# Neighbourhood attention with pairs of heads on the row halves, one pair of score banks and a shorter pipeline

**Profiler page.** The page is one execution under the profiler, slowest core; times in us unless marked ns, Lnnn a source line. Parts: engine busy times, 40 slices in busy tenths (PEclk is TensorE's granted clock), DMA queues, the critical chain, the costliest instruction groups (busy, mean ns, idle before and its releaser), DMA issues.

```text
span 2701.0 us, 32413 instructions
## 1 busy us (share of the span) xinstructions
PE 2584.8 (96%) x11546; PEld 2032.9 (75%) x11546; DVE 1183.5 (44%) x1634; ACT 595.4 (22%) x1116; POOL 1574.8 (58%) x1329
## 2 busy tenths in 40 slices
PE   7999988999999998998999999999999998999998
PEld 2776446888788886677788887888887776788886
DVE  4344665445433314676433323333213777533311
ACT  3222431111111102274111101111002443211100
POOL 2523014666666776533666676667776664666675
PEclk9999999999999999999999999999999999999999
DMA  6311432333233332200333333332332221323332
GB/s 231 127 41 52 143 117 93 102 93 101 87 100 93 101 101 79 80 1 24 101 95 94 100 101 102 94 100 93 101 108 85 69 65 41 94 93 101 93 106 81
DMA packets 69058, 249.07 MB, mean 92 GB/s; under 512 B 7664, under 2 KB 10224, under 8 KB 68336
## 3 DMA queue, kind: packets, MB, share of 16 engines
q1 hardware_dynamic: 63936, 232.81, 28.3%
q10 hardware_dynamic: 5040, 15.16, 1.6%
HBM read 245.85 MB, written 2.10 MB: 92 GB/s over the span
## 4 chain that ended last, share of the span: by engine, by line
PE 89%; DVE 6%; ACT 2%; issue 2%; DMA 1%; POOL 0%; SPq 0%; DVEq 0%; ACTq 0%; POOLq 0%
PE pb L386 69%; PE pb L837 3%; PE pb L781 2%; PE pb L445 2%; PE pb L796 1%; PE pb L554 1%; PE pb L740 1%; PE pb L822 1%; PE pb L805 1%; PE pb L427 1%; PE pb L484 1%; PE pb L527 1%; DVE ar L1279 1%; PE pb L594 1%; ACT tb L1141 1%
## 5 line engine op out<-in xcount | busy, mean ns | idle before, releaser
L386 PE MATMUL pb<-ar,w_hi 128*128 128x512 f32 x5600 | 1736.7, 391 | 11.5 <-DVE ar L1276 4.8
L386 PEld LDWEIGHTS pb<-ar,w_hi 128*128 128x128 f32 x5600 | 1049.0, 188 | 245.7 <-issue 13.1
L386 PE MATMUL pb<-ar,w_lo 128*128 128x512 f32 x2800 | 1090.8, 390 | 0.0
L302 POOL TENSOR_TENSOR w_lo<-raw,w_hi 128x1024 fp32r<-128x1024 f32 x396 | 990.8, 2502 | 33.1
L298 POOL TENSOR_TENSOR still<-still 128x1 f32<-128x1 f32 x396 | 81.0, 204 | 926.7 <-PE pb L386 622.9
L386 PEld LDWEIGHTS pb<-ar,w_lo 128*128 128x128 f32 x2800 | 526.2, 188 | 110.1
L299 POOL TENSOR_SCALAR w_hi<-raw 128x1024 fp32r<-128x1024 f32 x396 | 420.2, 1061 | 0.0
L1534 DVE TENSOR_TENSOR tb<-pb,nb 128x512 f32<-128x512 f32 x88 | 60.8, 691 | 417.9 <-PE pb L386 417.9
L1455 DVE SCALAR_TENSOR_TENSOR x<-pb,x 128x512 f32<-128x512 f32 x48 | 36.5, 760 | 380.8 <-PE pb L386 380.8
L1540 DVE TENSOR_TENSOR ar<-tb,ar 128x512 f32 x88 | 156.2, 1774 | 91.0 <-ACT ar L1084 91.0
L1084 ACT ACTIVATE ar<-tb 128x512 f32 x88 | 55.7, 633 | 531.2 <-DVE tb L1537 531.2
(11 more groups left out here) (197 smaller groups left out, 2303.5 us busy)
## 6 DMA issues: line engine op xcount, KB each, us to landing
raw<-wstream SPq DMA_DIRECT2D x444, 512.0 KB, 3.6
x<-xt ACTq DMA_DIRECT2D x2, 2048.0 KB, 9.1
rt<-nbias ACTq DMA_DIRECT2D x16, 192.0 KB, 2.4
tb<-dft ACTq DMA_DIRECT2D x1, 2048.0 KB, 10.9
out<-x ACTq DMA_DIRECT2D x8, 256.0 KB, 2.2
tb<-ctxt ACTq DMA_DIRECT2D x1, 1024.0 KB, 13.5
rt<-rope ACTq DMA_DIRECT2D x1, 1024.0 KB, 6.0
rt<-nmask ACTq DMA_DIRECT2D x1, 640.0 KB, 3.9
```

Source lines behind the costliest of these rows:

```text
L302: pool.tensor_tensor(w_lo[:, n % SPLIT, :], raw[:, j, :], w_hi[:, n % SPLIT, :].bitcast(F32), ALU.subtract).then_inc(s_split, 1)
L386: mm = pe.matmul(pb[:, bank, :], W[a][:, n % SPLIT, k * P:(k + 1) * P], rhs(b, k0 + k), start=(first and k == 0 and i == 0), stop=(last an ...
```

**Old kernel.**

| | before |
|---|---|
| median of 3 runs | 2706.48 us (2706.18 to 2708.1) |
| profiled execution, its own time | 2702.8 us |
| its span | 2701.0 us |
| mean granted clock of TensorE | 0.981 |
| TensorE matmuls busy | 2584.8 us (96%) |
| TensorE weight loads busy | 2032.9 us (75%) |
| VectorE busy | 1183.5 us (44%) |
| ScalarE busy | 595.4 us (22%) |
| GpSimd busy | 1574.8 us (58%) |
| share of TensorE in the chain of waits | 89% |

**Task.**

```python
def odd_mixer(h, w_qkv, rel_bias, w_out, rows):
    q, k, v = jnp.split(h @ w_qkv, 3, axis=-1)       # 16 heads of 64
    ...
    return neighbourhood_attention(q, k, v, rel_bias, rows) @ w_out

def neighbourhood_attention(q, k, v, rel_bias, rows):   # rows = 8, GRID_W = 64
    kh, kw = min(NA_KH, rows), NA_KW                    # 8 x 16 window
    ...
    s = jnp.einsum('bchd,bacwhd->bhcaw', q_r, k_win) * scale
    s = s + bias.transpose(0, 2, 1, 3)[None]
    p = jax.nn.softmax(s.reshape(bsz, h, GRID_W, kh * kw), axis=-1)
    return jnp.einsum('bhcaw,bacwhd->bchd', p.reshape(s.shape), v_win)
```

**Modification.** The unit of work becomes one pair of heads and one query block, 32 in all (w). The two heads of a pair lie on partitions 0 to 63 and 64 to 127 of the same q and k tiles; their score matmuls alternate pass by pass and write two banks, of which there is one pair instead of three single banks. The transposes have three banks instead of two. The probabilities transposed for the value product lie in one buffer of four query blocks for each head of the pair (O_PT) instead of a packed one with a zeroed block, and the value product is made for half of the tokens at a time, 5 blocks of 128 columns for each half. TensorE has 12 quarters of projections ahead of the loop instead of 9, two in each turn, at its end. The evictions of the value product come at the head of a turn of ScalarE and VectorE, and the negation of the maxima and the reciprocal of the sums act on two columns at once. The scales stay on VectorE. GpSimd adds bias and mask for two heads at a time, into ten buffers instead of six.

```diff
-        O_PT = [[ar[:, 21504 + 13 * P * (2 * b + s):21504 + 13 * P * (2 * b + s + 1)] for s in range(2)]
-                for b in range(2)]
-        O_P = [tb[:, :, :].rearrange("p a b -> p (a b)")[:, 3 * P * i:3 * P * (i + 1)] for i in range(6)]
-
-        def pt_tiles(u, part):
-
-            h, j = divmod(u, 4)
-            k0, n = chunks_of(j)[0], len(chunks_of(j))
-            first = j if j < 2 else j - 2
-            whole = O_PT[h % 2][part][:, first * P:(first + 12) * P].rearrange("p (k c) -> p k c", k=4)
-            return whole[:, k0:k0 + n, (j - first) * P:(j - first + 1) * P]
+        O_PT = [[area(21504 + 4096 * side + 2048 * s, 4, TOK) for s in range(2)] for side in range(2)]
+        O_P = [tb[:, :, :].rearrange("p a b -> p (a b)")[:, 3 * P * i:3 * P * (i + 1)] for i in range(10)]
...
-        C_BANKS = (4, 5, 3)
-        CT_BANKS = (6, 2)
+        C_BANKS = (4, 5)
+        CT_BANKS = (2, 3, 6)
...
-            def bias_mask(u):
-
-                h, j = divmod(u, 4)
+
+            def bias_mask(w):
+
+                hp, j = divmod(w, 4)
                 cs = chunks_of(j)
                 n, first, at_mask = P * len(cs), (cs[0] - j + 1) * P, BAND.index((j, cs[0])) * P
                 if j == 0:
-                    pool.wait_ge(s_nb[h % 2], 16 * (h // 2 + 1))
-                if u >= 6:
-                    pool.wait_ge(ct["t"], u - 5)
-                b0 = 256 + 384 * (h % 2) + first
-                pool.tensor_tensor(O_P[u % 6][:, 0:n], biases[:, b0:b0 + n], masks[:, at_mask:at_mask + n],
-                                   ALU.add).then_inc(ct["bm"], 1)
+                    pool.wait_ge(s_nb[hp % 2], 16 * (hp // 2 + 1))
+                if w >= 5:
+                    pool.wait_ge(ct["t"], 2 * (w - 5) + 2)
+                for side in range(2):
+                    b0 = 3 * P * side + first
+                    pool.tensor_tensor(O_P[2 * (w % 5) + side][:, 0:n], bias_buffer(hp)[:, b0:b0 + n],
+                                       masks[:, at_mask:at_mask + n], ALU.add).then_inc(ct["bm"], 1)
...
-                    for u in range(64):
-                        bias_mask(u)
-                        i = (u + 10) // 4
-                        if (u + 10) % 4 == 0 and i < groups:
+                    for w in range(32):
+                        bias_mask(w)
+                        i = 3 if w == 0 else (w + 7) // 2
+                        if (w == 0 or w % 2 == 1) and i < groups:
                             split(g0 + i, n0 + i)
...
-            def scores_c(u):
-                h, j = divmod(u, 4)
-                if u >= 3:
-                    pe.wait_ge(ct["mx"], u - 2)
-                pe.wait_ge(s_ev, TILE0["odd2_qk"] + 2 * (h // 2) + 2)
-                rows = slice(64 * (h % 2), 64 * (h % 2) + 64)
+            def scores_c(w):
+                hp, j = divmod(w, 4)
+                if w >= 1:
+                    pe.wait_ge(ct["mx"], w)
+                pe.wait_ge(s_ev, TILE0["odd2_qk"] + 2 * hp + 2)
                 lo, hi = chunks_of(j)[0], chunks_of(j)[-1] + 1
-                qq, kk = O_QK[(h // 2) % 2]
+                qq, kk = O_QK[hp % 2]
                 for i, (a, b) in enumerate(PASSES):
-                    mm = pe.matmul(pb[:, C_BANKS[u % 3], 0:(hi - lo) * P], qq[a][rows, j * P:(j + 1) * P],
-                                   kk[b][rows, lo * P:hi * P], start=(i == 0), stop=(i == 2))
-                mm.then_inc(ct["s"], 1)
-
-            def turn_c(u):
-                pe.wait_ge(ct["p"], u + 1)
-                if u >= 2:
-                    pe.wait_ge(ct["lo"], u - 1)
-                for c in range(len(chunks_of(u % 4))):
-                    mm = pe.transpose(pb[:, CT_BANKS[u % 2], c * P:(c + 1) * P], O_P[u % 6][:, c * P:(c + 1) * P],
-                                      ident)
-                mm.then_inc(ct["t"], 1)
-
-            WHOLE = [(1, 0, 4), (0, 0, 2), (2, 1, 4), (3, 2, 4)]
-
-            def values_c(n):
-
-                h, c = divmod(n, 4)
-                if c == 0:
-                    pe.wait_ge(ct["lo"], 4 * h + 4)
-                    if h >= 1:
-                        pe.wait_ge(ct["ylo"], h)
-                    if h < 2:
-                        pe.wait_ge(s_zero, 4 + 2 * h + 2)
-                k, q0, q1 = WHOLE[c]
-                for i, (a, b) in enumerate(PASSES):
-                    mm = pe.matmul(pb[:, 7, q0 * P:q1 * P], O_VY[a][:, h // 2 + 1, k * P:(k + 1) * P],
-                                   O_PT[h % 2][b][:, (3 * k + q0) * P:(3 * k + q1) * P],
-                                   start=(c == 0 and i == 0), stop=(c == 3 and i == 2))
-                if c == 3:
-                    mm.then_inc(ct["o"], 1)
+                    for side in range(2):
+                        rows = slice(64 * side, 64 * side + 64)
+                        mm = pe.matmul(pb[:, C_BANKS[side], 0:(hi - lo) * P], qq[a][rows, j * P:(j + 1) * P],
+                                       kk[b][rows, lo * P:hi * P], start=(i == 0), stop=(i == 2))
+                        if i == 2:
+                            mm.then_inc(ct["s"], 1)
+
+            def turn_c(w):
+                for side in range(2):
+                    n = 2 * w + side
+                    pe.wait_ge(ct["p"], n + 1)
+                    if n >= 3:
+                        pe.wait_ge(ct["lo"], n - 2)
+                    for c in range(len(chunks_of(w % 4))):
+                        mm = pe.transpose(pb[:, CT_BANKS[n % 3], c * P:(c + 1) * P],
+                                          O_P[2 * (w % 5) + side][:, c * P:(c + 1) * P], ident)
+                    mm.then_inc(ct["t"], 1)
+
+            HALVES = [[(1, 0, 2), (0, 0, 2), (2, 1, 2)], [(2, 2, 4), (3, 2, 4), (1, 2, 3)]]
+
+            def values_c(half, side):
+
+                hp, which = divmod(half, 2)
+                pe.wait_ge(ct["lo"], 4 * half + 2 + side + 1)
+                if side == 0 and half >= 1:
+                    pe.wait_ge(ct["ylo"], 2 * half)
+                for c, (k, q0, q1) in enumerate(HALVES[which]):
+                    o0 = 2 * P * side + (q0 - 2 * which) * P
+                    for i, (a, b) in enumerate(PASSES):
+                        mm = pe.matmul(pb[:, 7, o0:o0 + (q1 - q0) * P], O_VY[a][:, hp + 1, k * P:(k + 1) * P],
+                                       O_PT[side][b][:, k, q0 * P:q1 * P], start=(c == 0 and i == 0),
+                                       stop=(c == 2 and i == 2))
+                mm.then_inc(ct["o"], 1)
...
-            for n in range(9):
+            for n in range(12):
                 qk_piece(n)
-            for u in range(64 + 7):
-                if u < 64:
-                    scores_c(u)
-                if 3 <= u < 67:
-                    turn_c(u - 3)
-                if u + 9 < 64:
-                    qk_piece(u + 9)
-                if u >= 7:
-                    values_c(u - 7)
+            for w in range(32 + 4):
+                if w < 32:
+                    scores_c(w)
+                if 2 <= w < 34:
+                    turn_c(w - 2)
+                if w >= 4:
+                    values_c((w - 4) // 2, w % 2)
+                for n in (2 * w + 12, 2 * w + 13):
+                    if n < 64:
+                        qk_piece(n)
...
-            for u in range(64 + 7):
-                if u % 4 == 3 and (u + 5) // 4 < 16:
-                    qk_hi((u + 5) // 4)
-                if 3 <= u < 67:
-                    v = u - 3
-                    act.wait_ge(ct["t"], v + 1)
-                    if v % 4 == 0 and v >= 8:
-                        act.wait_ge(ct["o"], v // 4 - 1)
-                    if v in (0, 4):
-                        act.wait_ge(s_zero, 4 + 2 * (v // 4) + 2)
-                    cs = len(chunks_of(v % 4))
-                    act.activation(pt_tiles(v, 0), pb[:, CT_BANKS[v % 2], 0:cs * P]
-                                   .rearrange("p (a b) -> p a b", a=cs), ACT.Copy).then_inc(ct["hi"], 1)
-                if u < 64:
-                    h, j = divmod(u, 4)
-                    p = O_P[u % 6][:, 0:P * len(chunks_of(j))]
-                    act.wait_ge(ct["mx"], u + 1)
-                    act.activation(p, p, ACT.Exp, bias=tiny[:, 8 + u % 4:9 + u % 4],
-                                   accum_out=tiny[:, 12 + u % 4:13 + u % 4]).then_inc(ct["e"], 1)
-                    if j == 3 and h + 2 < 16:
-                        load_bias(h + 2)
-                if u >= 7 and (u - 7) % 4 == 3:
-                    h = (u - 7) // 4
-                    rows = slice(64 * (h % 2), 64 * (h % 2) + 64)
-                    act.wait_ge(ct["o"], h + 1)
-                    act.activation(O_VY[0][rows, h // 2, :], pb[rows, 7, :], ACT.Copy).then_inc(ct["yhi"], 1)
+            for w in range(32 + 5):
+                if w % 2 == 1 and (w + 3) // 2 < 16:
+                    qk_hi((w + 3) // 2)
+                if w >= 6 and w % 2 == 0:
+                    half = (w - 6) // 2
+                    hp, which = divmod(half, 2)
```

(121 more changed lines are left out.)

**Effect.** About level: a run takes 0.44% less time than it did.

| | before | after |
|---|---|---|
| median of 5 runs | 2706.23 us (2703.32 to 2708.1) | 2694.43 us (2693.02 to 2696.72) |
| ratio after / before | | 0.9956 (95% interval 0.9945 to 0.9967) |
| span of the profiled execution | 2701.0 us | 2693.6 us |
| TensorE matmuls busy | 2584.8 us | 2573.5 us |
| VectorE instructions | 1634 | 1586 |

The change makes the kernel faster by 0.44%, which is 11.9 us by the ratio (8.9 to 14.9 us). The forecast was 2689 us, between 2681 and 2698 us: the time lies in the range, 5 us above the likeliest value.

A forecast was written before the change was run, and what follows sets the result against it. The prediction took TensorE to set the pace in the changed stage, and VectorE at its end. Scores gain 20 us, less 2 for waits and 1 for the end: 17 us off 2706.5 gives 2689 us, between 2681 and 2698.

The forecast's parts named there:

- TensorE bounds the stage, so its time counts: In the changed attention stage, TensorE sets the pace: busy all 30 us from 2150 to 2180 us, VectorE 23.67 us.
- Half of the scores' 44.9 us goes, about 20 us net: Score matmuls of the stage: TensorE time of 44.9 us, partly overlapped with neighbours, halves, gaining about 20 us net.
- It comes from the overlap alone: Scores: both row halves run at once, six alternating matmuls of two heads taking 0.79 us, like three of one head.
- Transposes, projections and value products change nothing: TensorE's other work: transposes and projections stay; value products go from 11 to 10 blocks a head, 12 to 18 matmuls.
- VectorE fits, closely, with 2 us of waits: VectorE needs 4.6 us less about 0.15 a pair, TensorE 5.2; scales colliding with GpSimd cost 2 us of waits.
- The end of the stage, without projections, costs 1 us more: After projections run out, VectorE sets the pace; nine units become six pairs, draining in whole pairs: 1 us more.
- The other side, each pair waiting for the one before at 6.2 us: VectorE's order of evictions, row sums and scales makes pairs wait, 6.2 us instead of 5.2; near 2721 us; slower 0.04.

**Why the prediction was right, and where it was off.**

The main cause of the measured outcome is that the score products of the two heads of a pair run at the same time on the two row halves of TensorE. With both heads made to read the same row half, and the instructions otherwise the same, six score matmuls took 1.25 us instead of 0.72, the stage took 195.0 us instead of 184.8, and the kernel 2705.1 us (ratio 0.9983 to the kernel before, against 0.9956 for the change). By these ratios the overlap carries 7.3 of the 11.9 us.

The steps of the forecast follow, each with what was measured. The stage is the attention that changes; its lead runs from the first projection matmul to the first scores, its middle to the last projection matmul, its bare turns (no projections left for TensorE) to the last scores, its drain to the last value product.

- **TensorE bounds the stage, so its time counts.** Right. It was busy 155.95 of 156 us in the middle of the stage before.
- **Half of the scores' 44.9 us goes, about 20 us net.** Right in mechanism, but counted over too many pairs, and this is the term that was mis-sized. Scores now keep TensorE busy 23.4 us. A shorter score pays only in turns that TensorE paces, and those are 26 of the 32 pairs; in the last six VectorE is busy 21.8 of 24 us and TensorE 17.25. Lead and middle together fell from 168.1 to 149.1 us, but part of these 19.0 us is work that only moved: the middle held 27.5 pairs' worth of units before and holds 26 pairs now. An estimate of the moved work is 4.4 us: 1.5 pairs at 5.66 us, less two quarters of projections each (12.4 / 9 x 2 = 2.76 us, from the lead). So the same work became 14.6 us shorter, which is 26 times 5.66 - 5.10 us. The forecast's own figures give 20 x 26 / 32 - 2 = 14.3 us for these turns.
- **It comes from the overlap alone.** Not quite. I had taken it that the matmuls must alternate between the halves, as in an earlier attention of the same kernel; grouped by head they overlapped just as well (2693.1 us). And with no overlap 4.6 us of gain remained by the times (1.4 to 7.9 us), for which six matmuls in a row instead of two groups of three are the likely source: 1.25 instead of 1.44 us in a wide pair.
- **Transposes, projections and value products change nothing.** Near enough, and not tested by itself. In the whole stage value products kept TensorE busy 41.8 instead of 43.2 us and transposes 28.1 instead of 32.1 us; neighbours overlap in these busy times, so how much of that is time saved is not shown.
- **VectorE fits, closely, with 2 us of waits.** The idle time was about right: TensorE is idle 2.8 us in the middle. The mechanism was another one. I expected the waits at the scales and counted the merged negation as a saving. It costs instead: with two columns it waits for GpSimd's instruction and takes 0.94 us on average (0.15 with one column). Made as two instructions again, the middle took 128.5 us instead of 132.7, so the merge alone cost 4.2 us, twice the 2 us put for all waits. That the 26 turns still gained the 14.6 us of the estimate is partly luck: small gains that the forecast did not name made up for it.
- **The end of the stage, without projections, costs 1 us more.** About right once the moved work is taken off. Bare turns and drain together went from 29.9 to 35.7 us, 5.8 us more, of which 4.4 us is the moved work, so 1.4 us remain. Two things offset each other in it: a bare pair is dearer than two bare units were (the last six score groups lie 4.6 us apart, 2235.18 to 2258.24 us, against 3.7 us), and the drain was 2.3 us shorter in this trace, little more than it varies by.
- **The other side, each pair waiting for the one before at 6.2 us.** Did not come about in the middle (5.10 us a pair), where each turn has 2.9 us of projections for TensorE to do meanwhile. In the bare turns one step was 6.20 us.

The stage comes to 14.6 - 1.4 = 13.2 us instead of 17. By this account the missing 3.8 us are 20 x 6 / 32, the saving counted for the six pairs that TensorE does not pace. It is worked out from the traces, and no run tests it by itself.

What makes a bare pair dearer is narrowed down and not settled. It is not mainly TensorE's clock: with extra matmuls it stayed at 1.00 and the turns took 24.3 us instead of 23.9. It is not the single pair of score banks, at least for the last three pairs: with a second pair they took 24.0 us. ScalarE's eviction ahead of its exponentials made the bare turns 1.2 us shorter and negations of one column 1.5 us, but with the drain the first end took 34.9 us and the second 36.3, against 35.7, which the drain's variation covers. What is left is VectorE, busy 21.8 of 24 us, with its waits for GpSimd in that: in the longest step two scales took 2.74 us beside GpSimd's 2.36 us subtraction, and 0.62 us in the next. Apart from the negations, no run made its work less, so that stays open.

The measured 11.9 us and the 13.2 us of the stage agree within the interval (8.9 to 14.9 us). The profiled spans differ by 7.4 us, because that execution of the changed kernel reached the stage 3.2 us later and took 2.6 us longer behind it. The start of the stage varies by more than that in the traces of the changed kernel and its variants (2083.9 to 2090.3 us).

**What to carry to other kernels.**

Products with 64 rows, as these scores, leave a row half of TensorE free; bring two independent ones together on different row halves (here into different banks, which no run varied), and price the gain at half of their busy time (44.9 us became 23.4), but only for the turns in which TensorE sets the pace. Before merging small VectorE instructions, look at what GpSimd does at that moment: the negation that gained a second column gained a wait of up to 2.3 us beside GpSimd's 2.39 us subtraction, and everything behind it in order comes later. When the unit of work grows, count the turns at the end that have no filler work left, price them by the engine that sets those, and compare stages by the same work, since a boundary between two parts can move.

**What the runs showed of the hardware that was not expected.**

- Two groups of three matmuls, first all of rows 0 to 63 and then all of rows 64 to 127, took the same 0.72 us as six that alternate, with two under way from the start in both; six on one half took 1.25 us. The Trainium skill, "TensorE: Matmul & The Clock Gate", section "The mechanism", has tiles on different row groups overlap; the trace agrees, with the factor 1.25 / 0.72 = 1.7 for two halves of 384 columns. The same section has matmuls start and end strictly in program order; how the grouped ones come to the same time under that is open, since the records don't tell the two heads' matmuls apart.
- A VectorE tensor_scalar on 128 x 2 values took 2.30 us beside GpSimd's 2.39 us subtraction; on 128 x 1 values it took 0.15 us, started just as close behind the same subtraction.
- Three matmuls of 64 rows and 384 columns take 0.72 us when they stand alone between products of 128 rows, six on the same rows 1.25 us: 0.53 us for the three more. So, by that difference, about 0.19 us go to each group as such; this is an estimate that no run tests by itself.
